# Copied tiles awaited one by one, norm tiles halved between two engines, each pair's combine right behind its own down product

## The diff under test

The copies into `xT` and `yT` signal after every tile instead of after every bank, and TensorE waits in `copied` for each tile just before its first use, in the order `LANDING`, instead of for all eight before the first product. Of the second token tile, VectorE normalises the right half (`normed_right`) and ScalarE only the left. `add_rows` stands behind `down` in a pair and adds that pair's own product, so the addition on zeros at the start and the `add_rows` before the last `down` are gone, and three memsets with them; `combined` is raised once at the start instead. The router's logits go to bank 3 instead of bank 5. Cut to one line around each edit:

```diff
@@ -54,6 +54,7 @@
...
 PAR_DMAS = 15
+LANDING = [0, 2, 1, 3, 4, 6, 5, 7]
 GCOL, LN1, LN2, PRM = 32, 40, 56, 72
@@ -299,6 +300,7 @@
...
         var_ready, rstd_ready = sem("var_ready"), sem("rstd_ready")
+        normed_right = sem("normed_right")
         stats_ready, normed, scaled = sem("stats_ready"), sem("normed"), sem("scaled")
@@ -550,9 +552,8 @@
...
                     for k in (2 * b, 2 * b + 1):
-                        last = a.activation(xT[:, k, :], ps[4 + b][:, (k % 2) * SEQ:(k % 2 + 1) * SEQ], ACT.Identity,
-                                            bias=cw[:, at + KT + k:at + KT + k + 1], scale=cw[:, at + k:at + k + 1])
-                    last.then_inc(tr_act, 1)
+                        a.activation(xT[:, k, :], ps[4 + b][:, (k % 2) * SEQ:(k % 2 + 1) * SEQ], ACT.Identity,
+                                     bias=cw[:, at + KT + k:at + KT + k + 1], scale=cw[:, at + k:at + k + 1]).then_inc(tr_act, 1)
@@ -666,14 +667,15 @@
...
                     act.wait_ge(tr_bank, 4 + 12 * l + b + 1)
-                    a.activation(yT[:, 2 * b, :], ps[4 + b][:, 0:SEQ], ACT.Copy, scale=cw[:, GCOL + 2 * b:GCOL + 2 * b + 1])
+                    a.activation(yT[:, 2 * b, :], ps[4 + b][:, 0:SEQ], ACT.Copy,
+                                 scale=cw[:, GCOL + 2 * b:GCOL + 2 * b + 1]).then_inc(tr_act, 1)
                     a.activation(yT[:, 2 * b + 1, :], ps[4 + b][:, SEQ:2 * SEQ], ACT.Copy,
...
                         act.wait_ge(stats_ready, 4 * l + 2 * q + tt + 1)
-                        for half in range(2):
+                        for half in range(TT - tt):
                             last = a.activation(x[:, tt, half * CH:(half + 1) * CH], ps[2 * half + tt][:, :], ACT.Identity,
@@ -750,9 +752,9 @@
...
                     for k in (2 * b, 2 * b + 1):
-                        last = d.tensor_scalar(xT[:, k, :], ps[4 + b][:, (k % 2) * SEQ:(k % 2 + 1) * SEQ],
-                                               cw[:, at + k:at + k + 1], cw[:, at + KT + k:at + KT + k + 1], ALU.mult, ALU.add)
-                    last.then_inc(tr_dve, 1)
+                        d.tensor_scalar(xT[:, k, :], ps[4 + b][:, (k % 2) * SEQ:(k % 2 + 1) * SEQ],
+                                        cw[:, at + k:at + k + 1], cw[:, at + KT + k:at + KT + k + 1],
+                                        ALU.mult, ALU.add).then_inc(tr_dve, 1)
@@ -914,7 +916,8 @@
...
                     dve.wait_ge(tr_bank, 4 + 12 * l + b + 1)
-                    d.tensor_scalar(yT[:, 2 * b, :], ps[4 + b][:, 0:SEQ], cw[:, GCOL + 2 * b:GCOL + 2 * b + 1], None, ALU.mult)
+                    d.tensor_scalar(yT[:, 2 * b, :], ps[4 + b][:, 0:SEQ], cw[:, GCOL + 2 * b:GCOL + 2 * b + 1], None,
+                                    ALU.mult).then_inc(tr_dve, 1)
                     d.tensor_scalar(yT[:, 2 * b + 1, :], ps[4 + b][:, SEQ:2 * SEQ], cw[:, GCOL + 2 * b + 1:GCOL + 2 * b + 2],
@@ -931,6 +934,9 @@
...
                                                    ALU.mult, ALU.mult).then_inc(stats_ready, 1)
+                            if tt == 1:
+                                d.tensor_scalar(x[:, tt, CH:D], ps[2 + tt][:, :], mv[:, tt, 0:1], rstd[:, tt:tt + 1],
+                                                ALU.subtract, ALU.mult).then_inc(normed_right, 1)
@@ -944,7 +950,7 @@
...
                 dve.wait_ge(logits, l + 1)
-                st(d.tensor_tensor(lg[:, :, :], ps[5][:, 0:128].rearrange("p (t n) -> p t n", t=TT)[:, :, 0:36],
+                st(d.tensor_tensor(lg[:, :, :], ps[3][:, 0:128].rearrange("p (t n) -> p t n", t=TT)[:, :, 0:36],
                                    bc(rb36[:, :].unsqueeze(1), [P, TT, 36]), ALU.add))
@@ -1061,10 +1067,9 @@
...
-                dve.wait_ge(gathered, KT * (l + 1))
-                d.memset(wt, 0.0).then_inc(wt_ready, 1)
-                d.memset(ym[:, 0:CH], 0.0).then_inc(y_dve, 1)
-                d.memset(ym[:, CH:2 * CH], 0.0).then_inc(y_act, 1)
+                dve.sem_inc(wt_ready, 1)
+                dve.sem_inc(y_dve, 1)
+                dve.sem_inc(y_act, 1)
                 d.tensor_copy(pcur[:, :], pcol[:, :])
@@ -1099,6 +1104,8 @@
...
                 dve.wait_ge(normed, 4 * DEPTH + tt + 1)
+                if tt == 1:
+                    dve.wait_ge(normed_right, 2 * DEPTH)
                 d.tensor_tensor(x[:, tt, :], x[:, tt, :], lnp[:, 0, :], ALU.mult).then_inc(scaled, 1)
@@ -1114,13 +1121,15 @@
...
-            def transpose_rows(src, ready, n, idle=0):
+            def transpose_rows(src, ready, n, idle=0, right=0):
...
                     for k in range(KT):
+                        if right and (tt, k) == (1, KT // 2):
+                            pe.wait_ge(normed_right, right)
                         last = t.transpose(ps[4 + k // 2][:, (k % 2) * SEQ + tt * P:(k % 2) * SEQ + (tt + 1) * P],
@@ -1130,6 +1139,10 @@
...
             for l in range(DEPTH):
+                def copied(k, n):
+
+                    pe.wait_ge((tr_dve, tr_act)[k // 2 % 2], 12 * l + 4 * n + 2 * (k // 4) + k % 2 + 1)
+
                 def project(c, part):
@@ -1141,14 +1154,18 @@
...
                         j = part
-                        for k in range(KT):
+                        for k in LANDING:
+                            if (c, part) == (0, 0):
+                                copied(k, 0)
                             last = t.matmul(ps[b0 + j // 2][:, (j % 2) * SEQ:(j % 2 + 1) * SEQ],
...
                         tt = part // 2
-                        for k in range((part % 2) * KT // 2, (part % 2 + 1) * KT // 2):
+                        for k in LANDING[(part % 2) * KT // 2:(part % 2 + 1) * KT // 2]:
+                            if c == 8 and part < 2:
+                                copied(k, 1)
                             last = t.matmul(ps[b0 + tt][:, 0:n], src[:, k, tt * P:(tt + 1) * P], w[:, k, 0:n],
@@ -1157,10 +1174,8 @@
...
-                transpose_rows(x, normed, 4 * l + 1)
+                transpose_rows(x, normed, 4 * l + 1, right=2 * l)
                 pe.wait_ge(consts_ready, 1)
-                pe.wait_ge(tr_dve, 6 * l + 2)
-                pe.wait_ge(tr_act, 6 * l + 2)
                 def masked(dest, mm):
@@ -1284,19 +1299,17 @@
...
                 transpose_rows(y, y_ready, 2 * l + 1)
-                pe.wait_ge(tr_dve, 6 * l + 4)
-                pe.wait_ge(tr_act, 6 * l + 4)
                 for c in (8, 9):
...
                         project(c, part)
-                transpose_rows(x, normed, 4 * l + 3, WARM_NORM)
+                transpose_rows(x, normed, 4 * l + 3, WARM_NORM, right=2 * l + 1)
                 keep_warm(3, WARM_COPY)
-                pe.wait_ge(tr_dve, 6 * l + 6)
-                pe.wait_ge(tr_act, 6 * l + 6)
                 pe.wait_ge(wr_in, 32 * (l + 1))
                 for tt in range(TT):
-                    for k in range(KT):
-                        last = t.matmul(ps[5][:, tt * 64:tt * 64 + NG + NE], xT[:, k, tt * P:(tt + 1) * P], wr[:, k, :],
+                    for k in LANDING:
+                        if tt == 0:
+                            copied(k, 2)
+                        last = t.matmul(ps[3][:, tt * 64:tt * 64 + NG + NE], xT[:, k, tt * P:(tt + 1) * P], wr[:, k, :],
                                         start=(k == 0), stop=(k == KT - 1))
@@ -1325,10 +1338,12 @@
...
-                def combine():
-
-                    for tt in range(TT):
-                        for half in range(2):
+                def add_rows(n):
+
+                    pe.wait_ge(wt_ready, n + (l + 2))
+                    for half, made in ((0, y_dve), (1, y_act)):
+                        pe.wait_ge(made, n + (l + 2))
+                        for tt in range(TT):
                             last = t.matmul(ps[2 * half + tt][:, :], wt[:, tt * P:(tt + 1) * P], ym[:, half * CH:(half + 1) * CH],
@@ -1360,13 +1375,6 @@
...
                     last.then_inc(h_tr, 1)
-
-                def add_rows(n):
-
-                    pe.wait_ge(y_dve, n + l + 1)
-                    pe.wait_ge(y_act, n + l + 1)
-                    pe.wait_ge(wt_ready, n + l + 1)
-                    combine()
@@ -1391,9 +1399,9 @@
...
                     turn(n)
-                    add_rows(n)
                     arrived(gg, i + 1)
                     down(n, i + 1)
+                    add_rows(n)
                     arrived(gg, i + 2)
@@ -1401,6 +1409,7 @@
...
                 first_rows = [xs, xg[0][1]]
+                pe.sem_inc(combined, 1)
                 over = pe.value_load(tabw[0:1, ENTRIES:ENTRIES + 1], min_val=0, max_val=DEPTH)
```

## The computation

```python
def layer_norm(x, g, b):
    xf = x.astype(jnp.float32)
    mu = jnp.mean(xf, -1, keepdims=True)
    var = jnp.mean(jnp.square(xf - mu), -1, keepdims=True)
    return ((xf - mu) * lax.rsqrt(var + EPS) * g + b).astype(x.dtype)
...
def token_mixer(x, positions, w_in, b_fox_f, b_mlstm_i, b_mlstm_f, conv_w,
                g_fox, g_mlstm, g_moba, w_out):
    B, S, _ = x.shape
    z = jnp.einsum('bsd,dn->bsn', x, w_in)
    (fq, fk, fv, ff, mq, mk, mv, mi, mf, mo, bq, bk, bv) = jnp.split(
        z, np.cumsum(IN_SPLITS)[:-1].tolist(), axis=-1)
    heads = lambda u, h: u.reshape(B, S, h, -1)
    log_f = jax.nn.log_sigmoid(ff.astype(jnp.float32) + b_fox_f)
    y_fox = fox_attention(heads(fq, FOX_HEADS), heads(fk, FOX_HEADS), heads(fv, FOX_HEADS), log_f)
    qk = jax.nn.silu(causal_conv(jnp.concatenate([mq, mk], -1), conv_w))
    mq, mk = jnp.split(qk, 2, axis=-1)
    h = mlstm(heads(mq, MLSTM_HEADS), heads(mk, MLSTM_HEADS), heads(mv, MLSTM_HEADS),
              mi.astype(jnp.float32) + b_mlstm_i, mf.astype(jnp.float32) + b_mlstm_f)
    y_mlstm = jax.nn.sigmoid(mo) * h
    y_moba = moba_attention(partial_rope(heads(bq, MOBA_HEADS), positions),
                            partial_rope(heads(bk, MOBA_HEADS), positions),
                            heads(bv, MOBA_HEADS))
    y = jnp.concatenate([headwise_rms(y_fox, g_fox, FOX_HEADS),
                         headwise_rms(y_mlstm, g_mlstm, MLSTM_HEADS),
                         headwise_rms(y_moba, g_moba, MOBA_HEADS)], -1)
    return jnp.einsum('bsm,md->bsd', y, w_out)
...
def expert_ffn(xb, wg, wu, wd):
    return (jax.nn.silu(xb @ wg) * (xb @ wu)) @ wd

def hier_moe(x, w_grp, b_grp, w_exp_router, b_exp_router, w_gate, w_up, w_down):
    B, S, D = x.shape
    T = B * S
    h = x.reshape(T, D)
    grp_logits = (h @ w_grp).astype(jnp.float32) + b_grp
    g_sel = jnp.argmax(grp_logits, -1)
    p_grp = jnp.take_along_axis(jax.nn.softmax(grp_logits, -1), g_sel[:, None], 1)[:, 0]
    e_logits = jnp.einsum('td,dge->tge', h, w_exp_router).astype(jnp.float32) + b_exp_router
    e_logits = jnp.take_along_axis(e_logits, g_sel[:, None, None], 1)[:, 0]
    top_v, top_i = lax.top_k(e_logits, EXPERT_TOPK)
    gates = jax.nn.softmax(top_v, -1) * p_grp[:, None]
    expert_id = g_sel[:, None] * EXPERTS_PER_GROUP + top_i
    A = T * EXPERT_TOPK
    e_flat = expert_id.reshape(A).astype(jnp.int32)
    tok_flat = jnp.repeat(jnp.arange(T, dtype=jnp.int32), EXPERT_TOPK)
    w_flat = gates.reshape(A)
    order = jnp.argsort(e_flat)
    e_s, tok_s, w_s = e_flat[order], tok_flat[order], w_flat[order]
    counts = jnp.bincount(e_flat, length=N_EXPERTS)
    starts = jnp.cumsum(counts) - counts
    padded = ((counts + MOE_BLOCK - 1) // MOE_BLOCK) * MOE_BLOCK
    pends = jnp.cumsum(padded)
    pstarts = pends - padded
    dest = pstarts[e_s] + (jnp.arange(A, dtype=jnp.int32) - starts[e_s])
    P = A + N_EXPERTS * MOE_BLOCK
    NBLK = P // MOE_BLOCK
    buf = jnp.zeros((P, D), h.dtype).at[dest].set(h[tok_s])
    blk_e = jnp.minimum(jnp.searchsorted(pends, jnp.arange(NBLK) * MOE_BLOCK, side='right'),
                        N_EXPERTS - 1)
    ybuf = lax.map(lambda a: expert_ffn(a[0], w_gate[a[1]], w_up[a[1]], w_down[a[1]]),
                   (buf.reshape(NBLK, MOE_BLOCK, D), blk_e)).reshape(P, D)
    y_assign = (ybuf[dest] * w_s[:, None]).astype(h.dtype)
    y = jax.ops.segment_sum(y_assign, tok_s, num_segments=T)
    return y.reshape(B, S, D)
...
def reference(x, positions, w_in, b_fox_f, b_mlstm_i, b_mlstm_f, conv_w, g_fox, g_mlstm,
              g_moba, w_out, ln1_g, ln1_b, w_grp, b_grp, w_exp_router, b_exp_router,
              w_gate, w_up, w_down, ln2_g, ln2_b):
    for l in range(DEPTH):
        mix = token_mixer(x, positions, w_in[l], b_fox_f[l], b_mlstm_i[l], b_mlstm_f[l],
                          conv_w[l], g_fox[l], g_mlstm[l], g_moba[l], w_out[l])
        x = layer_norm(ALPHA * x + mix, ln1_g[l], ln1_b[l])
        ffn = hier_moe(x, w_grp[l], b_grp[l], w_exp_router[l], b_exp_router[l],
                       w_gate[l], w_up[l], w_down[l])
        x = layer_norm(ALPHA * x + ffn, ln2_g[l], ln2_b[l])
    return x
```

## The kernel as it stood

| what | value |
|---|---|
| median of three runs | 1342.26 us (1338.87 to 1342.57) |
| profiled execution, its own time | 1338.11 us |
| its span in the profile | 1336.0 us |
| TensorE matmul busy | 1233.6 us (92%) |
| TensorE weight load busy | 564.0 us (42%) |
| VectorE busy | 274.7 us (21%) |
| ScalarE busy | 147.8 us (11%) |
| GpSimd busy | 69.3 us (5%) |
| DMA read | 443.03 MB, 332 GB/s over the span |
| chain that ended last | PE 66%, DMA 28%, DVE 2%, ACT 1%, issue 1%, POOL 1% |
| granted TensorE clock, mean | 0.982 |

### Its profile

One profiled execution on the slowest core, in us unless ns is written; L12 is line 12 of the kernel. 1 busy time (PEld: TensorE's weight loads), 2 busy tenths in 40 slices (PEclk: granted clock), 3 DMA queues, 4 the chain that ended last, 5 costly groups with the idle time before them and its releaser, 6 DMA issues.

```text
span 1336.0 us, 14031 instructions
## 1 busy us (share of the span) xinstructions
PE 1233.6 (92%) x5262; PEld 564.0 (42%) x5262; DVE 274.7 (21%) x802; ACT 147.8 (11%) x371; POOL 69.3 (5%) x145
## 2 busy tenths in 40 slices
PE   8999899999998987998899998999999988889886
PEld 6685455333332322333376754643333323323322
DVE  1135334111111111111212442431111111111113
ACT  1223211000000000000022231210000000000001
POOL 1100100000000000000001000000000000000001
PEclk9999999999999999999999999999999999989998
DMA  7923632999999999999993116359999999999993
GB/s 268 393 71 126 252 127 95 429 430 425 429 428 426 429 426 428 429 426 428 369 377 133 47 81 252 126 207 428 429 427 428 429 427 428 428 427 429 426 419 139
DMA packets 61787, 444.92 MB, mean 333 GB/s; under 512 B 12176, under 2 KB 16416, under 8 KB 37664
## 3 DMA queue, kind: packets, MB, share of 16 engines
q1 hardware_dynamic: 55296, 443.66, 80.1%
q10 hardware_dynamic: 6432, 0.44, 0.3%
HBM read 443.03 MB, written 1.05 MB: 332 GB/s over the span
## 4 chain that ended last, share of the span: by engine, by line
PE 66%; DMA 28%; DVE 2%; ACT 1%; issue 1%; POOL 1%; SPq 0%; ACTq 0%; POOLq 0%; DVEq 0%
DMA ring<-in_w_gate_dram 28%; PE ps L1353 18%; PE ps L1152 13%; PE ps L1380 12%; PE ps L1145 6%; PE ps L1332 6%; PE ps L1324 2%; PE ps L1192 2%; PE ps L1361 1%; PE ps L1115 1%; PE ps L1124 1%; PE ps L1220 1%; PE ps L1169 1%; PE ps L1299 1%; PE ps L1196 0%
## 5 line engine op out<-in xcount | busy, mean ns | idle before, releaser
L1353 PE MATMUL ps<-ring,bufh 128*64 128x512 f32 x1024 | 235.9, 615 | 29.8 <-DMA ring<-in_w_gate_dram 25.2
L1353 PE MATMUL ps<-ring,bufb 128*64 128x512 f32 x960 | 233.6, 611 | 30.9 <-DMA ring<-in_w_gate_dram 19.5
L1380 PE MATMUL ps<-ring,bufr 128*64 128x512 f32 x1024 | 226.8, 595 | 0.0
L1353 PEld LDWEIGHTS ps<-ring,bufh 128*64 128x64 f32 x1024 | 79.3, 141 | 183.4 <-issue 150.6
L1353 PEld LDWEIGHTS ps<-ring,bufb 128*64 128x64 f32 x960 | 76.2, 141 | 165.9 <-issue 121.3
L1380 PEld LDWEIGHTS ps<-ring,bufr 128*64 128x64 f32 x1024 | 70.7, 137 | 152.2 <-issue 150.7
L1332 PE MATMUL ps<-xres,bufr 128*128 128x512 f32 x256 | 115.2, 592 | 0.0
L1152 PE MATMUL ps<-ring,arena 128*128 128x512 f32 (+2 forms) x320 | 115.1, 511 | 0.0
L1145 PE MATMUL ps<-arena,ring 128*128 128x256 f32 x384 | 86.6, 381 | 3.5 <-ACT arena L553 3.5
L1083 DVE TENSOR_TENSOR xres<-xres,ps 128x512 f32<-128x512 f32 x32 | 22.0, 688 | 317.9 <-PE ps L1353 317.9
L1085 DVE COPY bufr<-ps 128x512 f32<-128x512 f32 x32 | 22.1, 691 | 274.2 <-PE ps L1361 274.2
(11 more groups left out here) (281 smaller groups left out, 777.8 us busy)
## 6 DMA issues: line engine op xcount, KB each, us to landing
ring<-in_w_gate_dram SPq DMA_DIRECT2D x64, 2048.0 KB, 33.5
ring<-in_w_up_dram SPq DMA_DIRECT2D x64, 2048.0 KB, 35.0
ring<-in_w_down_dram SPq DMA_DIRECT2D x60, 2048.0 KB, 36.4
ring<-in_w_in_dram SPq DMA_DIRECT2D x12, 2048.0 KB, 18.2
ring<-in_w_out_dram SPq DMA_DIRECT2D x4, 2048.0 KB, 15.2
ring<-in_w_down_dram SPq DMA_DIRECT2D x8, 1024.0 KB, 31.1
ring<-in_w_in_dram SPq DMA_DIRECT2D x2, 1040.0 KB, 14.4
ring<-in_w_in_dram SPq DMA_DIRECT2D x2, 1024.0 KB, 12.6
```

The costliest lines, as they stand in the source:

```text
L1353: last = t.matmul(ps[bank][64 * q:64 * q + 64, :], rows[q][:, k, 0:SLOTS], slot(2 * (i % UNITS) + q)[:, k, :], start=(k == 0), stop=(k == ...
L1380: last = t.matmul(ps[6 + half][64 * q:64 * q + 64, :], hT[:, f, 64 * q:64 * q + 64], w[:, f, half * CH:(half + 1) * CH], start=(f == 0), s ...
```

## Expected

TensorE's chain of waits bounds the mixer, the DMA weight stream at about 428 GB/s the expert stage. 3.2 + 3.7 + 2.1 + 6.9 = 15.9 us off 1342.3 gives 1326.4 us, 8 times in 10 between 1320 and 1334.

## Timing with the edit

Faster: a run takes 0.5% less time than it did.

The changed kernel takes 1334.38 us (median of ten runs, 1331.17 to 1338.70) against 1342.28 us (1338.54 to 1343.30) before on the same chip. The ratio is 0.995 with a 95% interval of 0.9932 to 0.9967: by the ratio 6.7 us faster, with an interval of 4.4 to 9.1 us (the two medians themselves lie 7.9 us apart). So the two spans, 1336.0 and 1334.2 us, differ by less than the medians do, and single stretches must be compared, not the spans.

What follows compares the result with a forecast made beforehand.

Steps and rivals of the forecast that it cites:

- the mixers': Mixer stages: tile-by-tile copies before the first projection 3.2 us and the output projection 3.7 us, halved norms 2.1 us.
- the last addition of a layer "goes away, 6.9 us for both layers": Last pair of each layer: add_rows, 3.44 us between turn and down on TensorE, goes away, saving 6.9 us for both layers.
- The other pairs: Pairs before a layer's last: the addition only changes places, no new wait of weight should arise; nothing counted.
- its rival: Combine waits about 1 us behind its product in 32 pairs; with lower clock after, 1347 us; slower got 0.04.
- Copies tile by tile: Before the first projection: the 1.72 us wait for all eight copies nearly goes in both layers, 3.2 us.
- Ahead of the output projection: Mixer: the same pause for copies, 150.32 to 152.24, goes before the output projection, 3.7 us for two layers.
- Halved norm: Three norms that feed transposes: halving the second tile takes 0.7 of its 1.45 us off each, 2.1 us.
- the very end: End of the kernel: VectorE takes over the half norm just before its own scaling, so nothing was counted.

## Afterwards

### Why the prediction was right in direction and wrong in size

**The outcome and its main cause.** The kernel became 6.7 us faster (ratio 0.995, 0.9932 to 0.9967). The main cause that the runs show is that TensorE's waits in the two mixer stages closed, so that the weight stream of each expert stage starts earlier: the copies and the halved norms without the combine's move made the kernel 3.6 us faster (ratio 0.9973, 0.9961 to 0.9985), and 4.7 us faster with TensorE's waits in the mixers filled with idle matmuls in both kernels, so that the clock interferes less. The combine's move alone gave nothing (1.0008, 0.9993 to 1.0023). The 2 to 3 us between that and 6.7 us no run assigns.

By the traces of before and after the waits are: the first projection of layer 1 starts 1.0 us earlier (13.19 to 12.15), the transposes of y reach the output projection in 1.98 instead of 3.24 us at full clock (1.26 us in each layer), the second norm tile takes 0.73 us less ahead of each router (6.53 to 5.80), the boundary between the layers, from the last down product's end to the next projection, shrinks from 11.73 to 8.89 us, and the end of the kernel grows by 0.6 us. The sum is 1.0 + 2.5 + 1.5 + 2.8 - 0.6 = 7.2 us. Not all of it is the edits': 0.3 us of the boundary's is clock (with the waits filled it took 11.42 us before), and 0.8 us of the first projection's stands already in the warm-up matmuls at the kernel's start, which took 7.40 us in that execution of before and 6.57 us in that of the changed kernel. With the combine's move alone, copies untouched, the projection began at 12.39 us. That leaves about 6 us of waits; the two kernels with filled waits stand 7.0 us apart by their spans once 2.8 us of half clock are taken out, and 6.3 us once 0.7 us of their warm-up is too.

**Forecast: 1326 us, in 1320 to 1334; measured 1334.4.** Faster was right, the size was not: 15.9 us were counted, 6.7 measured, and the time lies just above the range. Of the 15.9 us, 6.9 were the combine's, whose move alone gave nothing, and 9.0 the mixers', of which about 6 stand in the traces and 3.6 to 4.7 in the medians.

**The step that failed: the last addition of a layer "goes away, 6.9 us for both layers".** The combine's move alone gave a ratio of 1.0008 (0.9993 to 1.0023), where 6.9 us would have been 0.995. The addition was on TensorE's chain in the last pairs, 3.44 us long, and that much was read correctly. What was missed is what it stood in front of. Ahead of the second-last down product the next limit was the landing of the down weights, 9.6 to 9.8 us behind the start of the last awaited gate product. TensorE had come there at 12.7 to 12.8 us, and 1.6 to 1.7 us of that was the gate product itself, partly at half clock (8.65 and 8.78 us instead of 7.09): at most 3.2 us could be saved there, 1.5 us at equal clock. Ahead of the last down product the addition had covered VectorE's copy of the transposed hidden rows, now 0.88 us of idle time. In the best ending with the move, from that gate product's start to the last down product's end, the last pairs shrank from 38.78 to 36.84 us, and 1.69 of the 1.94 us was the gate product's clock: of the 3.44 us a layer about 0.25 us are left at equal clock.

The rest is an exchange of slow products. In all ten endings traced without the move the gate product took 8.5 to 8.8 us; with it seven of eight gate products took 7.09 us, but in six of eight endings one down product took 8.7 to 8.8 us behind the new idle time. The mean ending is 38.7 us without the move and 38.5 us with it, 38.2 us when the two that carry added idle matmuls are left out.

**The other pairs: right that they don't count, for a different reason.** The forecast said that no new wait of weight should arise, and its rival that the combine would wait about 1 us behind its own product in each pair. The combine doesn't wait (in the chain it starts at 247.95, as the down product ends), but something else does: where TensorE sets the pace, the pair now waits for the hidden rows' copy, and a pair takes 26.2 us (251.58 to 277.74 from one product to the next in the chain) instead of 24.9 us. That costs nothing, since the expert stage goes by the weight stream: from the end of the first gate product to the start of the last awaited one it is 397.4 and 397.5 us before, 397.3 and 397.7 us after.

**Copies tile by tile: mechanism right, two terms too large.** In layer 1 1.5 us were counted and 1.0 came, 0.8 of it by the shorter warm-up: TensorE now waits for the first weights, which land at 12.15 us. With the copies alone, and a warm-up as long as before, it was 1.2 us (12.01). Ahead of the output projection 1.9 us a layer were read off the chain of waits, from the end of the transposes at 150.32. That end was read from a merged row that left six of the sixteen records out; the timeline of the kernel before has the transposes busy until 150.96 and the idle time behind them 1.27 us, and 1.26 us came:

```profile
149.00 1.96 PE L1124 MATMUL ps<-ident,xres 128*128 128x128 f32 x16 [2.30 <-DVE xres L869]
152.24 1.10 PE L1152 MATMUL ps<-ring,bufb 128*128 128x512 f32 x2 [1.27 <-DVE bufb L918]
```

**Halved norm: right but for the very end.** 0.7 us for each of three norms was forecast, 0.73 us came ahead of both routers. At the boundary between the layers the halved norm and the copies together gave 2.84 us, where 2.4 us were counted. At the very end nothing was counted and 0.6 us were lost: from the last down product's end to the end of the span 15.8 us became 16.4 us.

**The clock, not priced at all in the mixer.** Closing waits didn't keep the clock up: in the profiled execution of the changed kernel half clock cost 4.7 us in the mixers, at four places, and a second one has it at the same four within 0.3 us; in that of before it cost only 0.3 us. The copies alone, whose trace shows six such stretches there, gave 1.6 us where 5.4 us of waits were counted as closed. Idle matmuls in the waits of the kernel before made it 2.7 us faster (ratio 0.998, 0.9971 to 0.999) with no half clock in the mixers: so the kernel before probably loses about as much in its ordinary executions (none of these was traced), and the one that was profiled, 4.2 us below the median, was a favourable one. The forecast set a saving found in that trace against the median.

**What stays open.** Beside the other two edits the combine's move seems worth more than alone: with it 0.9952 (0.9939 to 0.9965), without it 0.9973 (0.9961 to 0.9985), on different chips. On the chip of the latter the changed kernel was run only with idle matmuls added behind the transposes of the hidden rows, 0.9958 (0.9943 to 0.9973), and these two intervals overlap. The endings show 0.2 to 0.5 us a layer. Whether the rest is chance of the clock or belongs to the move, single traces can't say.

### What to carry to other kernels

Before an operation on the critical path is counted as saved, look at what else is awaited at its end: here a 3.44 us addition had a weight landing and a copy right behind it, and about 0.25 us was left. Before two stretches are compared, look whether each product in them ran at the same clock: 1.69 of 1.94 us was one product. Where a stage runs by a stream of weights, ask only what starts the stream earlier and what follows its last byte, and treat all between as free. Compare the profiled execution's own time with the median first: here one was 4.2 us off, more than half of the measured effect, and the granted clock by stretches showed where.

### What the runs showed of the hardware

TensorE's clock fell to its lower level mostly right behind a wait, but not behind the same wait in every execution: the same product behind the same wait for down weights took 8.78 us (1288.84) in one execution of the changed kernel and 7.09 us (1288.02) in another. In the kernel with filled waits and both mixer edits it fell twice without a wait ahead: at 187.3 and 842.6 us, just behind and among the 32 router records of 36 columns (183.41 to 187.06 and 839.27 to 843.05 us), with no idle time before them. The page TensorE: Matmul & The Clock Gate of the Trainium skill (Part 1) names two states of the clock, 1.2 and 2.4 GHz, and says that the number of slow matmuls varies from run to run for the same kernel; the traces agree, with a granted clock of 0.5 or 1 in every stretch, and 0.99 to 1.12 us against 0.59 us for one matmul record of the first gate product.

At the end of the kernel VectorE's addition of two 128x1024 tensors takes 1.23 us alone and 3.24 us while GpSimd does the like. Timeline of the changed kernel:

```profile
1325.25 2.35 DVE L1109 TENSOR_TENSOR xres<-xres,ring 128x1024 f32<-128x1024 f32 x2
1326.55 3.25 POOL L542 TENSOR_TENSOR xres<-xres,ring 128x1024 f32<-128x1024 f32 x1 [2.13 <-DVE xres L1109]
1327.64 3.24 DVE L1111 TENSOR_TENSOR xres<-xres,ring 128x1024 f32<-128x1024 f32 x1
```

In the kernel before, GpSimd's operation slowed VectorE's second multiplication to 3.14 us and was over before the addition; with the halved norm the multiplications come back to back (2.35 us for two) and the addition is what it meets. In both kernels VectorE's operation ends 1.1 us behind GpSimd's (1331.69 and 1330.61 before, 1330.88 and 1329.80 changed), nearly its own 1.23 us, as if it had waited for the other to end. The page GPSIMD Engine Reference of the Trainium skill (Specifications) says that GpSimd's SBUF interfaces are shared with VectorE and contended by VectorE instructions with two SBUF inputs; the trace agrees.
